# Casting the first block's down weights memory to memory instead of into their slots

### Which function is being tuned?

```python
def swiglu(x, w1, w3, w2):
    return (jax.nn.silu(x @ w1) * (x @ w3)) @ w2

h = h + 0.5 * swiglu(rmsnorm(h, ffn1_norm), ffn1_w1, ffn1_w3, ffn1_w2)      # F1
z = rmsnorm(h, mix_norm) @ w_in
y_ssm = s5_mixer(z[..., :512], ...)        # state-space groups, a scan over the sequence
y_pool = pool_mixer(z[..., 512:], ...)     # causal pooling over 2, 4, 8, 16 steps
y = concatenate([rmsnorm(y_ssm, ...), rmsnorm(y_pool, ...)])
h = h + y @ w_out
h = h + 0.5 * swiglu(rmsnorm(h, ffn2_norm), ffn2_w1, ffn2_w3, ffn2_w2)      # F2
gate = sigmoid(rmsnorm(h, ple_gate_norm) @ w_ple_gate)
h = h + gate * rmsnorm(p @ w_ple_proj, ple_norm)
return rmsnorm(h, final_norm)
```

### What was edited?

The list of blocks cast into their slots becomes empty, and the function that did it goes. The eight down blocks of F2 are cast memory to memory, each ahead of one of the eight squares that GpSimd makes for window 2 (`xw == 2`, at the beginning of the first F2 phase). Their loads then go through SyncE's queue like all others: each waits for its slot and, the first time, for its cast. ScalarE's queue no longer writes these slots to the scratch. The two gate casts stay behind the squares.

```diff
-    cast_in = [("f2_up%d" % j, 0) for j in range(UPS, 11)] + [("f2_dn%d" % d, 0) for d in range(8)]
+    cast_in = []
...
             def x_squares(xw):
                 pool.wait_ge(*sum_full(("mix", xw - 1)))
                 for k in range(8):
+                    if xw == 2:
+                        cast("f2_dn%d" % k)
                     pool.wait_ge(xr_in[k % 4], 16 * (4 * (xw - 1) + 1 + k // 4))
                     pool.tensor_tensor(out=sqF[:, k, :], in0=xr[:, k % 4, :], in1=xr[:, k % 4, :], op=ALU.mult).then_inc(x_sq, 1)
...
-            def cast_to_slot(key):
-                n, name = load_nr[key], key[0]
-                before, half = loads[n - NSLOT], SIZE[name] // 2
-                pool.wait_ge(*used_up(before))
-                if before in cast_in:
-                    pool.wait_ge(w_cast[BPOS[before[0]]], 16)
-                pool.dma_start(out=wslots[:, n % NSLOT, 0:SIZE[name]].rearrange("p (a c) -> p a c", c=half),
-                               in_=wpack[BPOS[name], :, :, 0:half]).then_inc(w_fill[cast_in.index(key)], 16)
...
                 x_squares(i + 2)
                 if i == 0:
-                    for key in cast_in:
-                        cast_to_slot(key)
                     cast("gate0", "gate1")
                 add_embedding(i)
```

### Where does the old version spend its time?

One profiled execution on the slowest core, in us unless ns is written; L12 is line 12 of the kernel. 1 busy time (PEld: TensorE's weight loads), 2 busy tenths in 40 slices (PEclk: granted clock), 3 DMA queues, 4 the chain that ended last, 5 costly groups with the idle time before them and its releaser, 6 DMA issues.

```text
span 2641.7 us, 37507 instructions; the slowest of 8 cores (2614.7 to 2641.7 us)
## 1 busy us (share of the span) xinstructions
PE 2447.5 (93%) x12988; PEld 1112.3 (42%) x12988; DVE 1234.0 (47%) x2283; ACT 998.1 (38%) x1457; POOL 237.9 (9%) x206
## 2 busy tenths in 40 slices
PE   4676988987999999999999999999999999989897
PEld 1243433433444444444444444444444444434343
DVE  3662542463435544374435544374435544373334
ACT  4533332332424244243424244243424244223443
POOL 0000000100301020000301020100301030000130
PEclk9888988998999999999999999999999999999998
DMA  8999996579474536534474536534474536423342
GB/s 283 294 198 262 212 170 163 189 158 209 152 219 168 167 131 198 195 144 167 152 223 165 167 135 200 195 143 163 150 232 162 167 129 202 154 95 136 136 163 97
DMA packets 103029, 465.22 MB, mean 176 GB/s; under 512 B 11584, under 2 KB 11968, under 8 KB 70848
## 3 DMA queue, kind: packets, MB, share of 16 engines
q1 hardware_dynamic: 72144, 379.33, 43.7%
q0 software_dynamic: 8096, 24.77, 7.3%
q10 hardware_dynamic: 22608, 58.73, 6.6%
HBM read 445.62 MB, written 58.72 MB: 191 GB/s over the span
## 4 chain that ended last, share of the span: by engine, by line
PE 82%; DMA 10%; DVE 3%; ACT 3%; issue 1%; ACTq 0%; SPq 0%; DVEq 0%; POOLq 0%
PE psum L436 42%; PE psum L449 21%; PE psum L415 8%; DMA sb_e_bf<-wpack 5%; PE psum L546 4%; PE psum L562 2%; DMA sb_wslots<-wscratch 2%; PE psum L404 1%; ACT sb_wslots L1024 1%; PE psum L465 1%; PE psum L467 1%; DMA sb_wslots<-wpack 1%; DMA sb_hT<-wpack 1%; DMA wscratch<-sb_wslots 1%; DVE sb_R L1699 1%
## 5 line engine op out<-in xcount | busy, mean ns | idle before, releaser
L436 PE MATMUL psum<-sb_hnF,sb_wslots 128*128 128x512 bf16 x5632 | 1290.3, 385 | 29.5 <-DVE sb_hid L1389 19.4
L436 PEld LDWEIGHTS psum<-sb_hnF,sb_wslots 128*128 128x128 bf16 x5632 | 550.5, 99 | 707.3 <-issue 76.5
L449 PE MATMUL psum<-sb_hid,sb_wslots 128*128 128x512 bf16 x2816 | 627.7, 385 | 45.8 <-DMA sb_wslots<-wpack 19.8
L1389 DVE TENSOR_TENSOR sb_hid<-sb_silu_t,psum 128x512 bf16<-128x512 f32 x352 | 242.0, 688 | 742.0 <-PE psum L436 602.1
L449 PEld LDWEIGHTS psum<-sb_hid,sb_wslots 128*128 128x128 bf16 x2816 | 277.7, 99 | 390.6 <-issue 69.3
L928 ACT ACTIVATE sb_silu_t<-psum 128x512 f32<-128x512 f32 x352 | 210.1, 597 | 354.7 <-PE psum L436 332.4
L897 ACT ACTIVATE sb_sqF<-sb_hT 128x512 bf16<-128x512 f32 x200 | 122.1, 626 | 563.4 <-DVE sb_hT L1441 557.7
L1441 DVE SCALAR_TENSOR_TENSOR sb_hT<-psum,sb_hT 128x512 f32<-128x512 f32 x128 | 88.5, 692 | 439.0 <-PE psum L449 439.0
L2056 POOL TENSOR_TENSOR sb_R<-sb_R,sb_rstdE 128x512 f32<-128x512 f32 x56 | 81.1, 1447 | 1107.6 <-DVE sb_R L1629 1107.6
L415 PE MATMUL psum<-sb_hnM,sb_wslots 128*128 128x512 bf16 x744 | 167.9, 379 | 0.6 <-ACT sb_R L961 0.4
L546 PE MATMUL psum<-sb_yT,sb_wslots 128*128 128x512 bf16 x512 | 117.4, 383 | 2.3 <-DMA sb_wslots<-wscratch 2.3
(11 more groups left out here) (135 smaller groups left out, 1730.9 us busy)
## 6 DMA issues: line engine op xcount, KB each, us to landing
sb_wslots<-wscratch SPq DMA_DIRECT2D x211, 1024.0 KB, 5.5
sb_wslots<-wscratch SPq DMA_DIRECT2D x112, 704.0 KB, 5.2
sb_yT<-x SPq DMA_DIRECT2D x112, 256.0 KB, 6.4
sb_hT<-wpack SPq DMA_DIRECT2D x17, 1024.0 KB, 14.4
sb_hT<-x ACTq DMA_DIRECT2D x64, 256.0 KB, 5.1
out<-sb_hT ACTq DMA_DIRECT2D x64, 256.0 KB, 3.7
wscratch<-wpack POOLq DMA_DIRECT2D x15, 1024.0 KB, 34.1
wscratch<-sb_wslots ACTq DMA_DIRECT2D x13, 1024.0 KB, 12.2
```

Of the source, the lines that this page charges most:

```text
L436: ins = pe.matmul(up_bank(m, second), lhsT=slot_of(blk)[:, o:o + 128], rhs=hnF[:, k, :], start=k == 0, stop=k == 7)
L449: ins = pe.matmul(dn_bank(dt_), lhsT=slot_of(blk)[:, k * 128:(k + 1) * 128], rhs=hid[:, k, :], start=k == 0, stop=k == NM - 1)
L1389: return dve.tensor_tensor(out=o, in0=a, in1=b, op=op)
```

### What were the times without the change?

| | before |
|---|---|
| time, median of 2 runs | 2637.43 us (2636.86 to 2638.0) |
| profiled execution: its time, and the span of its slowest core (6) | 2643.26 us, 2641.7 us |
| spans of the eight cores | 2614.7 to 2641.7 us |
| TensorE busy | 2447.5 us, 93% of the span |
| VectorE, ScalarE, GpSimd busy | 1234.0, 998.1, 237.9 us |
| mean granted TensorE clock, core 6 | 0.967 |
| DMA engines, mean over the span | 176 GB/s |
| chain that ended last | TensorE 82%, DMA 10%, VectorE 3%, ScalarE 3% |

### Did it help?

The kernel now needs 0.55% more time.

| | before | after |
|---|---|---|
| time, median of the runs that the ratio compares | 2637.6 us (4 runs) | 2653.05 us (7 runs) |
| ratio of the times, with its 95% interval | | 1.0055 [1.0041, 1.0070] |
| profiled execution: time, span of its slowest core | 2643.26 us, 2641.7 us (core 6) | 2656.38 us, 2654.8 us (core 3) |
| spans of the eight cores | 2614.7 to 2641.7 us | 2640.5 to 2654.8 us |
| down half of the first F2 phase ends, slowest core | 631.9 us | 645.7 us |

The changed kernel is slower by 0.55%, about 15 us. In the two profiled executions, whose spans differ by 13.1 us, the whole difference is there when the first F2 phase ends: 645.7 - 631.9 = 13.8 us. Some executions of either kernel had one die at a lower granted clock and took longer; the medians and the ratio leave them out.

What follows compares the result with a forecast made beforehand. TensorE was taken to bound the kernel nearly everywhere, DMA the down half of the first F2 phase. A gain of 25 us there less 4 us for competition in the up half gave 21 us less, 2616 us, range 2609 to 2630.

Steps and rivals of the forecast that it cites:

- The down half: Second half of the first F2 phase, DMA-bound: 63.5 us should become 38.4 us, about 25 us less.
- The up half: First half of the first F2 phase: takes the eight casts in about 46 us of free DMA time, costing 4 us.
- The price: DMA time of the casts moved to the up half: 4.5 us each at 704 KB, 36 us for eight.
- The landing time: Up half: weight loads beside casts land in 17.8 us, mostly hidden by four slots at about 7 us per block.
- The mean share itself: Up half: DMA share of 0.52 over 95 us, read as about 46 us free for the casts.
- its danger: Up half: casts delay squares, ring of x and loads; TensorE stands 30 us, about 2650 us; no separate chance given.

### Why was the prediction wrong?

The forecast was 21 us less (2616 us, range 2609 to 2630); measured were about 15 us more (ratio 1.0055 [1.0041, 1.0070]). It was right on the half that it aimed at and wrong on the half that pays.

**The down half: right.** Forecast was that this half takes 38.4 us once its weights are cast ahead, instead of 63.5 us on the slowest core. It took 38.15 us on that of the changed kernel, 25.4 us less. On the median core 59.6 us became 38.1 us, a gain of 21.5 us.

**The up half: the step that failed.** The forecast put the eight casts into DMA time that the profile showed as free (a share of 0.52 over 95 us) and allowed 4 us for their competition with the weight loads and the loads of x. The up half grew by 42.3 us on the median core, from 100.4 to 142.7 us. With the eight casts left out (the down loads read other weights of the same size that were in the scratch already) and all else of the change kept, it took 106.5 us, the phase 144.6 instead of 180.9 us, and the kernel 0.9938 [0.9914, 0.9962] of the time before. So the main cause of the measured slowdown is the eight casts running beside the weight loads of the up half: they cost 36.3 us there, more than the 21.5 us that they gave back. The other 6.0 us of the 42.3 come with what else the change moves into this half, the two gate casts and the first loads of down blocks; no run splits them. Beside the eight casts the gates weigh more: held back until the down half, they took 12.0 us off the up half, and put 9.0 us onto the down half.

**Why free time did not pay for them.** Three readings of the trace were off:

- The price. Eight casts of 1,024 KB had been issued in an earlier stretch of 93 us (287 to 380 us), and I divided the 55.7% of it that the casting queue took by eight. The queue had moved 6.56 MB in that stretch, not eight blocks of 1.05 MB (8.4 MB). By bytes the price is 0.557 x 93 / 6.56 = 7.9 us of all engines per MB, and in the changed kernel 0.575 x 95 / 6.80 = 8.0 us. Eight casts are 5.77 MB, 46 us instead of 36, and the two gate casts, which the sum left out, 17 us more. The loads of this half also became dearer: 3.0 us of engine time per MB before (0.386 x 95 / 12.16), 4.0 us beside the casts (0.401 x 95 / 9.46). At these prices the 12.16 MB of loads and x take 49 us, and the sum is an estimate of 49 + 46 + 17 = 112 us in 95 us.
- The landing time. A load took 17.8 us to land beside casts in the earlier stretch, and I carried that over. There SyncE's queue moved 8.39 MB in 93 us, 90 GB/s; the first F2 phase's up half wants 128 GB/s and got 100. Here a load of 1,024 KB took 38.1 us. Fourteen loads go into the 100.4 us of the undisturbed up half, so a block lasts 7.2 us and a slot is refilled while three others are used, 21.5 us. A landing of 38.1 us exceeds that by 16.6 us, against a first stall of 17.0 us. This match is worked out, not isolated by a run, and it does not carry over to the second stall, 25.2 us ahead of `proj` (the block that projects the embedding): with the wait of SyncE's queue for the squares moved out of the way, `proj` still took 42.1 us to land (43.2 before that), and TensorE waited only 1.2 us for it, while a later block came 14.8 us late. Which block is late depends on when its load is issued and on the stalls before it; what the landing times show is that some block is.
- The mean share itself. If free time took up casts until it is used up, four of the eight should have cost little. With only four of them made, the phase was 15.2 us longer than with none. The engines had a share of 1.00 from 473 to 515 us, 0.97 to 554 us, and 0.28 after that: the free time that was left came after the stall. With the eight casts released one by one over the half and the gate casts held back, the share of the engines was 0.87, and stalls of 19.4 us were left on the slowest core.

**How the engines divided their time.** From 473 to 568 us the changed kernel's casting queue had 2345 packets processed and SyncE's queue 2232, nearly one for one in all. A cast packet took 0.575 x 95 x 16 / 2345 = 0.373 us of one engine and one of the loads 0.401 x 95 x 16 / 2232 = 0.273 us (0.225 us before). At 9.46 MB / 2232 = 4.24 KB of load per packet, one packet of each queue in turn on sixteen engines would give the loads 105 GB/s, against the 100 GB/s measured and the 128 GB/s that the half wants. This is worked out from the counts and times of the same stretch, so it restates them and does not test them. The Trainium skill, in "DMA: Bandwidth & Descriptors", section "Queues, rings and completion order", says that each engine takes turns between the queues for which it has work, a packet at a time. The packet counts of the whole stretch agree with that; shorter stretches do so less well (385 casting packets to 286 of the loads from 473 to 490 us, 401 to 539 from 508 to 525 us, 546 to 548 from 525 to 543 us). That turns of this kind are why the loads are slowed is therefore likely, not shown.

**The strongest other cause that was tried.** The forecast named as its danger that GpSimd's squares of x come late and hold SyncE's queue, which waits for them before it issues the next loads. That wait did appear (22.4 us between 500 and 530 us). With the third group of x loads, which waits for the squares, issued two up blocks later, the wait was gone, but the time stayed, 1.0056 [1.0035, 1.0077] against 1.0055 [1.0041, 1.0070] of the time before. The stalls moved to other blocks, 18.1 and 14.8 us the largest, and the up half was 3.9 us shorter. So this wait is a small part of the cause. The danger was named with the right place, the up half, and near the size (30 us of stalls against 42, about 2650 us against 2653), but with the wrong weight: it was taken as the unlikely case. It also counted on last casts that hold up the down half, which did not come (38.15 us), so that its 2650 us is near the measured time is partly luck.

**What gave the rest.** Stalls of 42.2 us on the slowest core came with slower matmuls behind them: the granted clock of the 95 us fell from 1.00 to 0.80, and the first groups after the stalls took 5.16, 1.86 and 5.52 us instead of 3.62, 1.03 and 3.62, 4.3 us together. On the median core the up half lost 42.3 us and the down half won 21.5 us; the medians of the whole phase, 160.6 and 180.9 us, differ by 20.3 us. On the slowest cores of the two profiled executions the up half lost 46.9 us (101.4 to 148.3) and the down half won 25.4 us, 21.5 us in all. The end of the phase moved by only 13.8 us, from 631.9 to 645.7 us, because the slowest core of the kernel before had begun the phase 7.7 us later than that of the changed kernel (466.9 against 459.2 us; the median cores began at 459.0 and 458.6 us). The change does nothing before that point, so that the time rose by less than the phase is a matter of which core was the slowest.

What stays open: how the engines share their time between the queues in short stretches, and whether the longer packets of the loads (0.225 to 0.273 us) come from this core's own casts or from those of the seven other cores in the same microseconds. No run separated the two.

### What carries over to other kernels?

Before moving DMA work into a stretch with a low mean share, compare rates, not shares: how many GB/s the loads there need, and what they get while the other queue is never empty, from the packets and times of both queues in a stretch where both are filled. Price a transfer by the bytes that a queue moved in a window, never by the number issued in it. Set the landing time of a load beside the depth of the prefetch in microseconds of use: here 38.1 us against 21.5 us, and the matmuls stalled. Look at the share slice by slice, too, for free time at the end of a stretch is of no use to loads that are late before it.

### What was not expected of the hardware?

- A cast of float32 to bf16 from memory to memory cost about 8 us of all 16 DMA engines per MB written (7.5 to 8.8 us in the profiles of this case), against 3.0 us per MB of SyncE's queue (bf16 weights and some float32 x) without casts of down blocks: some 5.8 us against 2.2 us for a block of 704 KB.
- The loads of that queue cost 4.0 us per MB beside the eight casts, a third more than without them; 3.5 us with four.
- Landing times grow far faster than the load on the engines. From 473 to 568 us the median of the 1,024 KB loads was 4.9 us with no down cast (share of the engines 0.60), 16.5 us with four (0.88) and 38.1 us with eight (0.98). The number of casts alone does not set it: with eight it was 27.8 us with the x loads issued later, 18.2 us with the gate casts held back, and 10.4 us with the casts released one by one as well.
